# Sample keys one query per head pair; page bias and sample values in four column groups; values in the state-space stage

**Profiler page.** How to read it: one execution, slowest core, us unless ns; L and a number is a source line. 1 busy time by engine, 2 the same in 40 slices (tenths; PEclk the granted TensorE clock), 3 DMA queues, 4 the chain that set the end, 5 groups by cost and what they waited for, 6 DMA issues and landing times. The chain is left out here.

```text
span 1275.5 us, 13841 instructions
## 1 busy us (share of the span) xinstructions
PE 1066.3 (84%) x4715; PEld 591.1 (46%) x4715; DVE 814.4 (64%) x1642; ACT 457.4 (36%) x808; POOL 250.6 (20%) x261
## 2 busy tenths in 40 slices
PE   1898758999999997999991556767899979689997
PEld 1675324344444443445540444544555557464442
DVE  1512876788888998379972599983434269752232
ACT  4213743466656540235550622233433223300010
POOL 0000000000000000133232277762555412000000
PEclk9998989999999998999995655678999979779999
DMA  8102014012122130320016666641433651461111
GB/s 287 41 5 96 40 45 158 20 39 102 42 102 99 43 109 25 105 105 35 25 60 146 211 196 203 202 140 40 126 108 108 181 170 34 167 206 66 66 38 37
DMA packets 74054, 128.43 MB, mean 101 GB/s; under 512 B 18740, under 2 KB 34540, under 8 KB 73476
## 3 DMA queue, kind: packets, MB, share of 16 engines
q1 hardware_dynamic: 62884, 85.38, 20.3%
q0 software_dynamic: 11104, 42.22, 10.3%
HBM read 103.23 MB, written 24.35 MB: 100 GB/s over the span
## 5 line engine op out<-in xcount | busy, mean ns | idle before, releaser
L745 PE MATMUL ps<-WA,hT 128*128 128x512 f32 x512 | 220.8, 593 | 0.1
L1135 DVE TENSOR_SCALAR_CACHE_REDUCE R<-scores,bracket 128x384 f16<-128x384 f32 (+2 forms) x192 | 168.9, 942 | 1.1
L745 PEld LDWEIGHTS ps<-WA,hT 128*128 128x128 f32 x512 | 97.0, 190 | 121.3 <-issue 121.1
L590 POOL TENSOR_TENSOR WK<-WK,pt 128x512 f16<-128x512 f16 x32 | 46.8, 1472 | 399.5 <-DVE WK L1195 399.5
L925 ACT ACTIVATE XB<-XB,bracket 32x4100 f16<-32x4100 f32 x32 | 118.6, 3707 | 0.0
L817 PE MATMUL ps<-hT,WA 128*128 128x512 f32 x256 | 112.4, 593 | 0.0
L2031 DVE CUSTOM_DVE_ANT_0 R<-ps,R 128x128 f32<-128x128 f32 (+7 forms) x64 | 46.6, 750 | 71.3 <-PE ps L1532 58.1
L1443 POOL DMA_INDIRECT hT<-in_cache_k,row_index x64 | 67.2, 1050 | 65.0 <-POOLq L1241 31.5
L1443 POOL DMA_INDIRECT hT<-in_cache_v,row_index x64 | 62.5, 977 | 66.9 <-PE ps L1590 52.5
L817 PEld LDWEIGHTS ps<-hT,WA 128*128 128x128 f32 x256 | 47.5, 190 | 55.5 <-issue 55.4
L645 PE MATMUL ps<-WA,hT 128*128 128x296 f32 x256 | 65.0, 413 | 0.4 <-ACT hT L846 0.4
(11 more groups left out here) (376 smaller groups left out, 1819.4 us busy)
## 6 DMA issues: line engine op xcount, KB each, us to landing
WA<-in_w_in SPq DMA_DIRECT2D x7, 2048.0 KB, 8.6
XB<-in_x_prompt SPq DMA_DIRECT2D x16, 512.0 KB, 7.2
out_proj<-QIT SPq DMA_DIRECT2D x32, 256.0 KB, 2.0
QIT<-out_proj SPq DMA_DIRECT2D x32, 256.0 KB, 4.0
XB<-out_proj SPq DMA_DIRECT2D x3, 2048.0 KB, 13.3
xbc_t<-R SPq DMA_DIRECT2D x8, 528.0 KB, 2.6
hT<-in_w_out SPq DMA_DIRECT2D x1, 4096.0 KB, 12.9
out_y_prompt<-R SPq DMA_DIRECT2D x8, 512.0 KB, 2.9
```

Source lines behind the costliest of these rows:

```text
L590: nc.gpsimd.tensor_tensor(OBV[par][:, 1, :, :].rearrange("p c (b t) -> p c b t", t=TD), OB[par].rearrange("p c (b t) -> p c b t", t=TD), p ...
L745: ins = pe.matmul(ps[0:m, t % 3, :], hT[:, k, t * P:t * P + m], W[:, buf, k, :], start=(k == 0), stop=(k == KT - 1))
L1135: V.tensor_scalar(junk[:, offs[n]:offs[n] + L], SC[:, offs[n]:offs[n] + L], mid[:, k:k + 1], None, ALU.is_ge, ALU.add, accum_out=cnt[:, k: ...
```

**Starting point.**

- median of 3 runs: 1277.76 us (1274.73 to 1280.47)
- profiled execution: 1277.28 us, span 1275.5 us
- mean granted TensorE clock: 0.901
- PE / DVE / ACT / POOL busy: 84% / 64% / 36% / 20%
- second block begins: about 689 us
- HBM read, written: 103.23 MB, 24.35 MB

**Reference program.**

```python
# attention group, 8 heads x 64: an indexer scores all keys, the best 256 of each row are kept
_, sel = lax.top_k(index_scores(qi, wi, ki_all, q_pos, k_pos), 256)
bias   = rel_bias[rel_bucket(dist)]                    # T5 relative bias, 32 buckets
logits = einsum('bthd,btkhd->bthk', q, ksel) * 64**-0.5 + bias
att    = einsum('bthk,btkhd->bthd', softmax(logits), vsel) * silu(gate)
# for the sample rows ksel and vsel are rows of the paged cache, picked by sel, or the 4 new rows
# state-space group (SSD), 8 heads x 64, state 128, chunks of 128 rows:
Y_diag = (C @ B.T * L) @ X ; states = decay-weighted B.T @ X ; Y_off = C @ carried state
out = x + rmsnorm(concat(att, rmsnorm(y * silu(z))) @ w_out)
```

**Patch.**

- **Page bias.** The one-hots of four queries are made together (`quad(k)`, 8 quads) into four buffers, and `page_bias(k)` multiplies them with the bias table as weights: a strip `pstrip` of 128 columns, of which 32-column windows put 8 columns in the query's rows. Four matmuls of 32 x 256 go to the four 32-row groups of bank 7, where they stay, slots along the free axis, as start of an accumulation. All of it stands at the head of TensorE's and VectorE's lists, quads 4 to 7 between the transposes of k. The sample's q, k and gate are transposed in bank 4 instead of 7.
- **Keys.** One query in each of the 32 pairs. The logits are scaled by themselves, and transposed by a matmul with the identity that adds onto the bias in bank 7 (`slot_logits`), behind the loop. GpSimd issues one key gather in each unit from the fifth on.
- **Softmax of the sample** runs in the first chunks of the state-space stage; the probabilities are copied once into two pairs of strips (four copies on ScalarE), which replaces the 64 small copies.
- **Values.** `values(k)`, 8 of them, one in each chunk iteration from 1 on and one at the end: eight matmuls with 32-column weights and 512 columns, four queries side by side in the column groups, two halves. GpSimd gathers 8 value tiles at the end of the attention and then 8 in each chunk from chunk 2 on, behind the skip product; the order of the tiles follows the quads.
- **Homes.** The sample's conv rows go where row block 0 was (`cvs`), block 0 has its own place (`cvc[0]`); carried states go to bank 6 one chunk later and are kept in `hT`; w_out is loaded in two halves, the first before the z gates of chunk 2, the second after the last value matmul. Conv rows come in three loads and no longer wait for the values. Own columns and the mix of the sample heads move into and behind the stage.

```diff
+        pstrip = KIT[:, 768:896]
+        strip = [[QITf[:, 1024:1536], QITf[:, 2880:3392]], [QITf[:, 0:512], QITf[:, 512:1024]]]
+        wo2 = [a.rearrange("p (k n) -> p k n", k=4) for a in (Wf[:, 0:4096], hTf[:, 0:4096])]
+        def quad(k):
+            return [NS // 2 * (k // 4) + 4 * j + k % 4 for j in range(4)]
...
 # SyncE
+                sp.wait_ge(s_key_sums, 2 * NS)
+                sp.dma_start(cvc[0], ...[:, :, 0:P]).then_inc(s_conv_in[0], 16)
                 for n in range(done, NT):
                     block_io(n)
-                    if n == 2:
-                        sp.wait_ge(s_G_used, 4 * NS)
+                sp.dma_start(cv[:, :, P:3 * P], cv_rows[:, :, P:3 * P]).then_inc(s_conv_in[1], 16)
+                sp.wait_ge(s_mask_bias, NA)
...
+                sp.wait_ge(s_probs_T, PFILLS[NA])
                 for b in range(BD):
                     sp.dma_start(H0N[:, b], ...)
+                sp.dma_start(wo2[0], w_out[:, 0:4, :]).then_inc(s_w_out, 16)
...
                 sp.wait_ge(s_G_used, 128)
-                sp.dma_start(wo, ...)
+                sp.dma_start(wo2[1], w_out[:, 4:8, :]).then_inc(s_w_out, 16)
 # GpSimd
-                    for tile in range(NG + 2 * (u - 2), NG + 2 * (u - 1)) if 2 <= u < NS + 2 else ():
-                        gather(tile)
-                    if u >= AT_NEW + 2:
-                        ...
+                    if u >= 4:
+                        gather(NG + u - 4)
+                for tile in range(NG + NA - 4, 2 * NS + NG):
+                    gather(tile)
                 for n in range(NT):
                     ... # skip product of chunk n
+                    if n >= 2:
+                        for tile in range(2 * NS + NG * (n - 1), 2 * NS + NG * n):
+                            gather(tile)
 # TensorE
+                def page_bias(k):
+                    pe.wait_ge(s_page_strip, 2)
+                    pe.wait_ge(s_last_hot, 4 * (k + 1))
+                    grp, t = k // 4, k % 4
+                    for j in range(4):
+                        ins = pe.matmul(ps[32 * j:32 * j + 32, 7, 256 * grp:256 * grp + 256], pstrip[:, 24 + 24 * t:56 + 24 * t], OHn[j],
+                                        start=(k == 0), stop=False, skip_group_check=True)
+                    ins.then_inc(s_slot_bias, 1)
+                for k in range(4):
+                    page_bias(k)
...
+                def values(k):
+                    if k % 4 == 0:
+                        new_values(k // 4)
                     for half in range(2):
+                        for j in range(4):
+                            n = 2 * NS + 8 * k + 4 * half + j
+                            at = 32 * (4 * j + k % 4) + 24 - 8 * (k % 4)
+                            pe.wait_ge(s_G[n % NG], 16 * (n // NG + 1))
+                            pe.matmul(ps[32 * j:32 * j + 32, 7, :], strip[half][k // 4][:, at:at + 32], G[n % NG], start=False,
+                                      stop=(half == 1 and k % 4 == 3), skip_group_check=True).then_inc(s_G_used, 1)
...
                 chunk_a(0)
-                pe.wait_ge(s_sample_att, 3)
-                pe.wait_ge(s_h0_in, 16 * BD)
                 for n in range(NT):
                     if n + 1 < NT:
                         chunk_a(n + 1)
                     chunk_b(n)
-                    carried_state(n)
+                    if n == 0:
+                        probs_back()
+                        pe.wait_ge(s_h0_in, 16 * BD)
+                    else:
+                        carried_state(n - 1)
+                        if n == 1:
+                            pe.wait_ge(s_back_out, 5)
+                        values(n - 1)
+                carried_state(BD - 1)
+                values(7)
 # VectorE
+                for k in range(8):
+                    if k:
+                        dve.wait_ge(s_slot_bias, k)
+                    for j, q in enumerate(quad(k)):
+                        V.tensor_scalar(OHn[j], iota[:, :], slot31[:, q:q + 1], None, ALU.is_equal).then_inc(s_last_hot, 1)
...
-                    for step in (2 * p, 2 * p + 1):
-                        if step < NS:
-                            key_logits(step)
-                        sample_part(step)
+                    if p < NS:
+                        key_logits(p)
+                    if p == NS:
+                        scale_logits()
...
+                    if n == 0:
+                        sample_normalise()
+                    if n == 5:
+                        own_columns(0)
```

More of the change, by code:

```diff
@@ L1564, in att_pv @@
                                 ins.then_inc(s_pv, 1)
-                def page_bias(q):
-                    pe.wait_ge(s_last_hot, q + 1)
-                    for half in range(2):
-                        col = (half * NS + q) * H
-                        ins = pe.matmul(ps[:, 7, col:col + H], OHn[q % 2][:, half * P:(half + 1) * P], pbias[:, H * (q % TD):H * (q % TD) + H],
-                                        start=True, stop=True)
-                    ins.then_inc(s_slot_bias, 1)
                 def new_values(grp):
@@ new lines, in slot_logits @@
+                def slot_logits():
+                    pe.wait_ge(s_slot_logits, 1)
+                    for grp in range(2):
+                        for half in range(2):
+                            at = grp * 256 + half * P
+                            ins = pe.matmul(ps[:, 7, at:at + P], Lsb[:, half * 256 + grp * P:half * 256 + grp * P + P], ident[:, :],
+                                            start=False, stop=True, skip_group_check=True)
+                    ins.then_inc(s_slot_logits_T, 1)
@@ L1719, in _ @@
                 ins.then_inc(s_sample_ssd, 1)
+                pe.wait_ge(s_own_sums, 4)
+                for grp in range(2):
+                    ins = pe.transpose(ps[:, 7, grp * P:(grp + 1) * P], own2[:, grp].rearrange("p c d -> p (c d)"), ident[:, :])
+                ins.then_inc(s_own_T, 1)
                 pe.wait_ge(s_sample_ssd_out, 6)
@@ L1850, in _, with sample_exp @@
-                for q in range(NA - AT_NEW, NS):
-                    fill_strips(q)
+                evac_wait(act, PFILLS[NA])
+                act.wait_ge(s_pv, NA)
+                def sample_exp():
+                    act.wait_ge(s_sample_max, 2)
+                    for grp in range(2):
+                        nc.scalar.activation(SMx[:, grp, :], SMx[:, grp, :], ACT.Exp, bias=smst[:, 1, grp:grp + 1],
+                                             accum_out=smst[:, 2, grp:grp + 1]).then_inc(s_sample_exp, 1)
@@ new lines, in probs_evac @@
+                def probs_evac():
+                    act.wait_ge(s_strips_zero, 2)
+                    act.wait_ge(s_back_T, 1)
+                    for half in range(2):
+                        for grp in range(2):
+                            at = half * 256 + grp * P
+                            nc.scalar.copy(strip[half][grp].rearrange("p (q c) -> p q c", c=32)[:, :, 24:32],
+                                           ps[:, 7, at:at + P].rearrange("p (q h) -> p q h", h=H)).then_inc(s_back_out, 1)
+                    act.wait_ge(s_back_T, 2)
+                    nc.scalar.copy(Pnew, ps[0:NS, 6, 0:256]).then_inc(s_back_out, 1)
```

254 lines of the change are left out of this document (108 added, 146 removed).

**Estimate beforehand.** VectorE was taken to bound the early attention pairs, TensorE the late ones, and both to be near full in the state-space stage; 1277.3 + 11.5 - 100.8 + 26.5 + 1 = 1215.5, forecast 1215 us, range 1183 to 1248.

**Outcome.** The kernel now needs 4.6% less time.

The kernel after takes 1220.0 us (median, 1217.6 to 1221.2) against 1278.9 (1274.7 to 1280.5) of the kernel before: a ratio of 0.954, 95% interval 0.951 to 0.957, 4.6% less time. 1215 was forecast, with a range of 1183 to 1248. The profiled execution took 1219.6 us with a span of 1217.8.

The account below looks back on a forecast made before the run.

Parts of the forecast that it names:

- Step 1: Start of the second block: one-hots and page-bias matmuls placed ahead delay the first logits, +11.5 us (+5 to +17).
- Step 2: Attention pairs 0 to 15: without one-hots, page bias and half the key logits, 71 us (61 to 80) against 129.1.
- TensorE at its lower level is late next: Pairs 0 to 15: TensorE at 1.2 GHz, 6.0 us a pair in block 3, limits instead of VectorE's 4.5.
- rival D: State-space stage: VectorE's operations hold the gathers up, +3 us in seven rounds, 1237 us, at most 1276; chance 0.10.
- Step 3: Pairs 16 to 31 to the attention's end: values go, VectorE limits at 7.0 us a pair, 119 us against 161.7.
- rival B: Late pairs: TensorE's clock bounds them, half of the way +24 us (1239), the whole +47 (1262); chance 0.14.
- the prediction's own signs of being wrong: Late pairs with granted clock below 0.8 or VectorE idle, or state-space chunks at 8 or above 15 us.
- Step 4: State-space stage: the values' gathers now run here, one round of eight per chunk, 116 us against 89.4, +26.5 (+0 to +60).
- GpSimd is late next: State-space stage: GpSimd's eight gathers and skip product, 12.2 us a round, set the pace of the chunks.
- rival C: State-space stage: column groups don't overlap and the clock falls, 27.4 us a round in place of 12.2, 1337; chance 0.04.
- Step 5: Tail: own columns and the mix stand beside work of TensorE and ScalarE, +1 us (0 to +4).
- Rival E: Early pairs: turn-taking of TensorE, VectorE and ScalarE keeps 8 us in a pair, 1273 us; chance 0.02.

Follow-up runs that it names:

- e3: Kernel after with the sample keys taken two a pair in pairs 0 to 15, as in the kernel before, none in pairs 16 to 31: 1247.3 us.
- e4: Kernel before with the samples' page bias left out (no one-hot comparisons, no page-bias products): 1272.6 us, ratio 0.994 to the kernel before.
- e9: Kernel after with key logits ahead of evictions in VectorE's list in three pairs of four, not in a block's first: 1210.3 us.
- e1: Kernel after with the gathers of value tiles 8 to 63 left out, the values formed from the eight tiles already there: 1191.3 us.
- e6: Kernel after with TensorE's wait for the carried states behind the first value products, and those ahead of the carried-state products: 1213.5 us.
- e2: Kernel after with the value products 128 columns wide instead of 32, all on the same output partitions: 1235.5 us.
- e7: Kernel after with sixteen value tiles instead of eight and both halves of the output weights loaded late: 1214.2 us.
- e12: Kernel before with the gathers of key tiles 8 to 63 left out, one-hots and page bias kept: 1273.0 us, ratio 0.993.

**Why the prediction was right, and where it was not.**

The total was right to 5 us, but two steps have the right size by a wrong account.

**Step 1 (+11.5, measured +4.3)** was sized too high, beneath its lower bound of +5. The fours of comparisons were priced at 2.6 us beside gathers and 1.6 after them, and took 1.14 to 1.60, since a gather lengthens them by 0.04 us at most and mask additions come only once there. A four with its products took 2.57 us, and the last four ran between TensorE's transposes with products of 0.64 us at the higher clock. The 11.7 us behind shifted whole, as said.

**Step 2 (71, measured 70.8).** The terms were -19.3 for the comparisons and -46.8 for the keys, with "TensorE at its lower level is late next" to stop the fall at 71. Measured: -7.8 and -50.4 (e3; -8.3 for the comparisons in e4), and TensorE is busy only 49.7 of 70.8 us at a granted clock of 0.67, while VectorE has 64.8 of them. VectorE stayed late. The step that failed is the price of a comparison: its busy time of 0.642 us was taken for its worth, and nearly half of that was time in which GpSimd held it, with its mask additions and not with the gathers beside which the prediction put it. The error in the removal and the wrong floor cancelled, so that the 71 was right by luck.

For this the Trainium skill has a rule (SBUF — State Buffer, "SBUF: two separate sides"): VectorE and GpSimd share one pair of ports under a lock, and whichever of them starts first keeps it for the whole instruction; a VectorE operation with two inputs in SBUF needs it only against a GpSimd operation that reads SBUF. The traces agree on who meets whom: products take 0.685 us beside gathers and 1.39 beside mask work. On the order of starts they don't, as the records have it: a product of the kernel before that started at 796.60 us, 0.23 before the addition at 796.83, was still the one held and took 1.52 us. The prediction drew on another section of that page for gathers held up by VectorE (rival D). That side is held too, but less: in pairs 0 to 15 of the kernel before, gathers beside a product took 1.11 us in the mean and the others 0.95.

**Step 3 (119, measured 125.5).** The keys did what was said, no value product is left in the loop, and granted clock was 0.92, so rival B is out. "VectorE above 90% busy, 7.0 us a pair" failed: it was busy 101 of 125 us, and idle there was one of the prediction's own signs of being wrong. Pairs took 7.1 to 7.6 us inside blocks 5 and 6. The missing 6.5 us are put down to the turn-taking that step 2 allowed for and step 3 did not, VectorE waiting 18.5 us for transposes with key logits queued behind. e9 shows that these waits can be filled: with another order, the same instructions take 12 us less.

**Step 4 (+26.5, measured +30.1).** "GpSimd is late next" is shown by e1: without the gathers the stage is 30 us shorter. The first gathered round ended 15.4 us after the first values' round (15 forecast), five more took 11.5 to 12.3 (12.2 forecast) and the last 10.0, and from the first values to the end it took 86.8 (89). The part that was off is the start: first values 32.7 us into the stage instead of 27, with the states' wait passed at 22.2 instead of 19. e6 shows that the wait's place in TensorE's list costs 8.6 us of B. The column groups, whose failure rival C needed, overlap 3.7 times (e2).

**Step 5 (+1, measured -1.4)** is within what executions differ by.

Rival D gave 3 us a round; gathers ran on for 1.95 us at the longest, but the mean did not move (1.06 us). Rival E is out with pairs of 4.4 us. Open is how much of the 3.1 us that B lost in e7 comes from the gathers' traffic and how much from their place in time; no run parts these.

**What to carry to other kernels.**

Busy time isn't worth: where two engines hold one another, the price of an operation is its shortest duration in the trace (min, not mean), and the held part moves to the next operation in line. To name the holder, sort an operation's durations by what the other engine ran meanwhile; a run that leaves one neighbour out also moves the others, as e12 did. After moving work, look at what is queued behind each wait on an in-order engine, and move what needs nothing of that wait ahead of it, but not ahead of an operation that starts a longer chain. When a chain of small transfers by one engine becomes the pace of a stage, start it sooner, deepen its buffers and take its other work away; here the three added.

**What the runs showed of the hardware that was not expected.**

- A comparison of 128 x 256 fp32 on VectorE takes 0.34 us at the least and 0.67 in the mean beside GpSimd's additions (30 of e12); gathers beside it add 0.04 at most (fours of 1.14 to 1.29 us). A two-operand product of 128 x 512 takes 0.67 at the least, 0.685 in the mean beside a gather alone (32 of the kernel before), 1.39 beside mask work (17) and 1.98 at the longest, which met a copy and an addition.
- 16 instructions on four column groups, 32 x 512 each, take 1.92 us; as full-width ones 7.03.
- The granted clock was higher where TensorE waited less for VectorE: 0.92 from 798.8 to 924 us in the kernel after at 75% busy, 0.97 in the same stretch of e9 (801.6 to 915.0) at 78%.
